# Strassen products of a feed-forward pair accumulate on in shared PSUM banks

### What is the reference?

```python
def rms_norm(x, g):
    xf = x.astype(jnp.float32)
    y = xf * lax.rsqrt(jnp.mean(xf * xf, axis=-1, keepdims=True) + EPS)
    return (y * g.astype(jnp.float32)).astype(x.dtype)

def swiglu_ffn(x, g, w_in, w_out):
    h = rms_norm(x, g)
    gate, up = jnp.split(h @ w_in, 2, axis=-1)
    return (jax.nn.silu(gate) * up) @ w_out

def trunk_layer(x, pe, mixer, ffn1, mix_g, merge_w, ffn2, ple):
    x = x + 0.5 * swiglu_ffn(x, *ffn1)
    ...
    x = x + 0.5 * swiglu_ffn(x, *ffn2)
    ...
```

### What does the change do?

The products of a pair are made in another order (S2 T2 and S3 T3 trade places) and go to three banks, not seven: products 1, 3, 5 and 7 to the third bank of the pair, 2 and 4 to the first, 6 to the second. A later product is added by the matmuls to what already stands in its bank. ScalarE copies the partial sums after products 1, 2 and 3 to SBUF, and TensorE waits for the copy before it goes on in that bank; VectorE makes three sums of a copy and a bank, and the fourth quarter is the third bank itself, which the sigmoid and the multiplications read from PSUM. A pair takes four places in the count of banks, not seven (one of them is skipped), and TensorE asks for all its banks before the first product.

```diff
-B11, T1, T3, T2, T4, B21, B22 = range(7)
-PAIR_ORDER = [(A11, B11), (S1, T1), (S3, T3), (S4, B22), (S2, T2), (A12, B21), (A22, T4)]
+B11, T1, T2, T3, T4, B21, B22 = range(7)
+PAIR_ORDER = [(A11, B11), (S1, T1), (S2, T2), (S4, B22), (S3, T3), (A12, B21), (A22, T4)]
+PAIR_BANK = [2, 0, 2, 0, 2, 1, 2]
+OPENS, LINKS, CLOSES = (0, 1, 5), (0, 1, 2, 4), {3: 1, 5: 1, 6: 2}
...
-E_PLAIN, E_PAIR, E_OUT = 4, 7, 16
+E_PLAIN, E_PAIR, E_OUT = 4, 4, 16
...
             def pair(group, e, slot, first=None):
+                sq = strassen_pair(2 * group + slot, group // FF_GROUPS)
+                pe.wait_ge(psum_free, e + 2 - (BANKS - 1))
                 for n, (block, operand) in enumerate(PAIR_ORDER):
                     if n < 4:
                         pe.wait_ge(pair_lo_done, 4 * (2 * group + slot) + n + 1)
...
-                    free_bank(At(e + n))
+                    if n in (2, 3, 4):
+                        pe.wait_ge(step_read, 3 * sq + n - 1)
+                    if n == 6:
+                        pe.wait_ge(corner_read, sq + 1)
                     for k in range(KH):
                         cols = slice(k * P, (k + 1) * P)
-                        mm = three(psum[:, (e + n) % BANKS, 0:HN],
+                        mm = three(psum[:, (e + PAIR_BANK[n]) % BANKS, 0:HN],
                                    (pair_hi[slot][:, block, cols], h2_hi[:, operand, k, :]),
-                                   (pair_lo[slot][:, block, cols], h2_lo[:, operand, k, :]), k == 0, k == KH - 1)
-                    mm.then_inc(psum_full, 1)
+                                   (pair_lo[slot][:, block, cols], h2_lo[:, operand, k, :]),
+                                   n in OPENS and k == 0, k == KH - 1, onto=n not in OPENS)
+                    if n in LINKS:
+                        mm.then_inc(step_full, 1)
+                    else:
+                        mm.then_inc(psum_full, CLOSES[n])
...
-            def first_product(e):
-                if e.base:
-                    act.wait_ge(psum_free, (e - 1).v)
-                act.wait_ge(psum_full, (e + 1).v)
-                act.activation(steps[:, 0, :], psum[:, e.mod(BANKS), 0:HN], ACT.Copy).then_inc(step_read, 1)
+            def copy_step(sq, e, step):
+                if step == 0:
+                    act.wait_ge(psum_free, (e - 2).v)
+                act.wait_ge(step_full, (sq.times(4) + step + 1).v)
+                act.activation(steps[:, step, :], psum[:, (e + PAIR_BANK[step]).mod(BANKS), 0:HN],
+                               ACT.Copy).then_inc(step_read, 1)
...
                     out_hi(act, group - 1, number, 0)
-                    first_product(e)
+                    copy_step(sq, e, 0)
                     out_hi(act, group - 1, number, 1)
+                    copy_step(sq, e, 1)
+                    copy_step(sq, e, 2)
...
                     block_hi(act, q + 2, number, group + 1, 0, 0)
-                    first_product(e + 23)
-                    for n in range(1, 4):
-                        block_hi(act, q + 2, number, group + 1, 0, n)
+                    for n in range(3):
+                        copy_step(sq + 1, e1, n)
+                        block_hi(act, q + 2, number, group + 1, 0, n + 1)
...
-            def first_quarters(sq, e, out):
-                dve.wait_ge(step_read, (sq + 1).v)
-                dve.wait_ge(psum_full, (e + 5).v)
-                dve.tensor_tensor(steps[:, 1, :], steps[:, 0, :], bank(e + 4), ALU.add).then_inc(psum_free, 1)
...
+            def quarters(sq, e, out):
+                dve.wait_ge(step_read, (sq.times(3) + 3).v)
+                dve.wait_ge(psum_full, (e + 1).v)
+                dve.tensor_tensor(quarter(out, 0), steps[:, 2, :], bank(e), ALU.add).then_inc(psum_free, 1)
+                dve.wait_ge(step_full, (sq.times(4) + 4).v)
+                dve.tensor_tensor(quarter(out, 1), steps[:, 1, :], bank(e + 2), ALU.add).then_inc(corner_read, 1)
+                dve.wait_ge(psum_full, (e + 2).v)
+                dve.tensor_tensor(quarter(out, 2), steps[:, 0, :], bank(e + 1), ALU.add).then_inc(psum_free, 1)
 
             def last_gate_part(last, number, e):
...
-                block_lo(dve, At(2 * last + 1), number, 1, 0)
-                quarters(sgroup.times(2), e, gate2, (True, False))
-                block_lo(dve, At(2 * last + 1), number, 1, 1)
-                quarters(sgroup.times(2), e, gate2, (False, True))
+                for n in range(2):
+                    block_lo(dve, At(2 * last + 1), number, 1, n)
+                quarters(sgroup.times(2), e, gate2)
...
+                    if n < 3:
+                        dve.tensor_tensor(quarter(gate2, n), quarter(gate2, n), quarter(prod2, n), ALU.mult).then_inc(gated, 1)
+                    else:
+                        dve.tensor_tensor(quarter(gate2, n), bank(e + 2), quarter(prod2, n), ALU.mult).then_inc(psum_free, 2)
...
```

More of the change, by code:

```diff
@@ L64 @@
 B_PIECES, T_PIECES = 2 * KH + KH, 4
-QUARTERS = [(1, 1), (0, 1), (0, 0), (1, 0)]
-QUARTER_FREE = [3, 5, 6, 7]
+QUARTERS = [(0, 1), (1, 1), (0, 0), (1, 0)]
 MERGE_OUT = [(0, 0), (0, 1), (1, 0), (1, 1), (0, 2), (1, 2)] + [(m, c) for m in range(2, KD) for c in range(NCH)]
 U_FFN = FF_GROUPS * 6
-E_PLAIN, E_PAIR, E_OUT = 4, 7, 16
+E_PLAIN, E_PAIR, E_OUT = 4, 4, 16
 OUT_SLOTS = {2: (1, 2), 1: (0, 1)}
@@ L470, in build @@
         out_lo_done = sem("out_lo_done")
+        step_full = sem("step_full")
         step_read = sem("step_read")
-        partial = sem("partial")
+        corner_read = sem("corner_read")
         sig2_done = sem("sig2_done")
@@ L705, in _, with three @@
         def _(pe):
-            def three(out, hi, lo, first, last, then=None):
+            def three(out, hi, lo, first, last, then=None, onto=False):
                 for n, (w, m) in enumerate(((hi[0], hi[1]), (hi[0], lo[1]), (lo[0], hi[1]))):
-                    mm = pe.matmul(out, w, m, start=first and n == 0, stop=last and n == 2)
+                    mm = pe.matmul(out, w, m, start=first and n == 0, stop=last and n == 2, skip_group_check=onto)
                     if then is not None and n == 0:
@@ L876, in pair @@
                         pe.wait_ge(pair_lo_done, 4 * (2 * group + slot) + n + 1)
-                    if first is not None and operand in (T1, T3, T2, T4):
+                    if first is not None and operand in (T1, T2, T3, T4):
                         pe.wait_ge(h2_lo_done, (B_PIECES + T_PIECES) * first + B_PIECES + operand)
-                    free_bank(At(e + n))
+                    if n in (2, 3, 4):
+                        pe.wait_ge(step_read, 3 * sq + n - 1)
+                    if n == 6:
+                        pe.wait_ge(corner_read, sq + 1)
                     for k in range(KH):
                         cols = slice(k * P, (k + 1) * P)
-                        mm = three(psum[:, (e + n) % BANKS, 0:HN],
+                        mm = three(psum[:, (e + PAIR_BANK[n]) % BANKS, 0:HN],
                                    (pair_hi[slot][:, block, cols], h2_hi[:, operand, k, :]),
-                                   (pair_lo[slot][:, block, cols], h2_lo[:, operand, k, :]), k == 0, k == KH - 1)
-                    mm.then_inc(psum_full, 1)
+                                   (pair_lo[slot][:, block, cols], h2_lo[:, operand, k, :]),
[4 more added lines that the diff above has]
+                        mm.then_inc(psum_full, CLOSES[n])
             def group_out(group, e, hi, lo, ahead=0):
@@ L913, in ffn @@
                         pair(g, ev, 0, number if i == 0 else None)
-                        group_out(g - 1, ev + 7, hid2_hi, hid2_lo)
-                        pair(g, ev + 23, 1)
+                        group_out(g - 1, ev + E_PAIR, hid2_hi, hid2_lo)
+                        pair(g, ev + E_PAIR + E_OUT, 1)
                     if t == 0:
@@ L919, in ffn @@
                     pair(last, ev, 0)
-                    pair(last, ev + 7, 1)
-                    group_out(last - 1, ev + 14, hid2_hi, hid2_lo, 2)
-                    group_out(last, ev + 30, last_hi, last_lo, 1)
+                    pair(last, ev + E_PAIR, 1)
+                    group_out(last - 1, ev + 2 * E_PAIR, hid2_hi, hid2_lo, 2)
+                    group_out(last, ev + 2 * E_PAIR + E_OUT, last_hi, last_lo, 1)
             def unit_products(q0, q1):
@@ L1189, in difference_hi @@
             def difference_hi(number, operand):
-                act.wait_ge(turned_t, 4 * number + operand)
+                act.wait_ge(turned_t, 4 * number + {T1: 1, T2: 3, T3: 4, T4: 4}[operand])
                 act.activation(h2_hi[:, operand, :, :], t_raw[:, operand - 1, :, :], ACT.Copy).then_inc(h2_hi_done, 1)
-            def first_product(e):
-                if e.base:
-                    act.wait_ge(psum_free, (e - 1).v)
-                act.wait_ge(psum_full, (e + 1).v)
-                act.activation(steps[:, 0, :], psum[:, e.mod(BANKS), 0:HN], ACT.Copy).then_inc(step_read, 1)
@@ L1200, in gate_sigmoid @@
-            def gate_sigmoid(group, e, n):
```

(132 more changed lines are left out.)

### What did one profiled run look like?

One profiled execution on the slowest core, in us unless ns is written; L12 is line 12 of the kernel. 1 busy time (PEld: TensorE's weight loads), 2 busy tenths in 40 slices (PEclk: granted clock), 3 DMA queues, 4 the chain that ended last, 5 costly groups with the idle time before them and its releaser, 6 DMA issues.

```text
span 2526.2 us, 46783 instructions
## 1 busy us (share of the span) xinstructions
PE 2483.7 (98%) x17978; PEld 2348.3 (93%) x17978; DVE 1853.0 (73%) x3437; ACT 1019.6 (40%) x1920; POOL 817.2 (32%) x628
## 2 busy tenths in 40 slices
PE   8999999999999999999999999999999999999999
PEld 8999999999998788788789989899999999999999
DVE  7888889888888776555443434598888898888874
ACT  5333444333345675556511111244343343333441
POOL 2555532555534000111100000136655135555320
PEclk9999999999999999999999999999999999999999
DMA  5222222222224111222121101122222222222212
GB/s 184 101 101 84 101 107 78 84 101 101 84 76 149 48 58 35 72 72 63 47 97 46 44 34 45 65 76 101 95 98 101 83 77 99 101 98 104 77 34 96
DMA packets 62137, 209.41 MB, mean 83 GB/s; under 512 B 8000, under 2 KB 10856, under 8 KB 61824
## 3 DMA queue, kind: packets, MB, share of 16 engines
q1 hardware_dynamic: 61696, 206.64, 23.2%
q10 hardware_dynamic: 256, 0.08, 0.0%
HBM read 192.11 MB, written 16.15 MB: 82 GB/s over the span
## 4 chain that ended last, share of the span: by engine, by line
PE 87%; DVE 9%; issue 2%; DMA 1%; ACT 1%; SPq 0%; DVEq 0%; ACTq 0%
PE psum L709 67%; PE psum L945 7%; PE psum L1109 5%; PE psum L975 2%; PE psum L1018 2%; PE psum L994 2%; DVE h_lo L1534 1%; PE psum L1036 1%; DMA other_raw<-w_units 1%; DVE w_lo L662 1%; DVE gate_lo L626 1%; ACT probs L1381 1%; DVE probs L1833 0%; DVE h_lo L1600 0%; DVE b_raw L1574 0%
## 5 line engine op out<-in xcount | busy, mean ns | idle before, releaser
L709 PE MATMUL psum<-hid_hi,w_hi 128*128 128x272 f32 (+2 forms) x1536 | 452.5, 295 | 1.8 <-DVE x L1678 1.8
L709 PE MATMUL psum<-hid_lo,w_hi 128*128 128x272 f32 (+2 forms) x1536 | 452.3, 294 | 0.0
L709 PE MATMUL psum<-hid_hi,w_lo 128*128 128x272 f32 (+2 forms) x1536 | 451.6, 294 | 0.0
L709 PE MATMUL psum<-h_hi,gate_hi 128*128 128x272 f32 x1216 | 356.0, 293 | 16.6 <-DVE steps L1633 13.4
L709 PE MATMUL psum<-h_hi,other_hi 128*128 128x272 f32 x1216 | 352.9, 290 | 3.3 <-DVE steps L1633 2.7
L709 PE MATMUL psum<-h_hi,gate_lo 128*128 128x272 f32 x1216 | 354.2, 291 | 0.0
L709 PE MATMUL psum<-h_lo,gate_hi 128*128 128x272 f32 x1216 | 352.4, 290 | 0.0
L709 PE MATMUL psum<-h_hi,other_lo 128*128 128x272 f32 x1216 | 352.1, 290 | 0.0
L709 PE MATMUL psum<-h_lo,other_hi 128*128 128x272 f32 x1216 | 350.7, 288 | 0.0
L2079 POOL TENSOR_TENSOR hid_lo<-prod,hid_hi 128x272 fp32r<-128x272 f32 x160 | 157.1, 1011 | 545.0 <-ACT hid_hi L1211 368.1
L1678 DVE SCALAR_TENSOR_TENSOR x<-psum,x 128x272 f32<-128x272 f32 x736 | 286.2, 429 | 33.2 <-PE psum L709 32.2
(11 more groups left out here) (238 smaller groups left out, 5516.5 us busy)
## 6 DMA issues: line engine op xcount, KB each, us to landing
w_raw<-w_units SPq DMA_DIRECT2D x149, 512.0 KB, 3.3
gate_raw<-w_units SPq DMA_DIRECT2D x88, 512.0 KB, 3.9
other_raw<-w_units SPq DMA_DIRECT2D x88, 512.0 KB, 4.0
x<-x_t SPq DMA_DIRECT2D x16, 272.0 KB, 6.9
x_saved<-x SPq DMA_DIRECT2D x8, 544.0 KB, 6.6
x<-x_saved SPq DMA_DIRECT2D x8, 544.0 KB, 8.6
f_keys<-f_cumulative SPq DMA_DIRECT2D x4, 1024.0 KB, 6.2
y_out<-x SPq DMA_DIRECT2D x7, 544.0 KB, 5.7
```

Source lines behind the costliest of these rows:

```text
L709: mm = pe.matmul(out, w, m, start=first and n == 0, stop=last and n == 2)
```

### How fast was the old version?

| | before |
|---|---|
| median of three runs | 2530.59 us (2525.28 to 2530.62) |
| span of the profiled execution | 2526.2 us |
| TensorE matmuls, busy | 2483.7 us (98%) |
| VectorE, busy | 1853.0 us (73%) |
| ScalarE, busy | 1019.6 us (40%) |
| GpSimd, busy | 817.2 us (32%) |

### Faster or slower?

Slower: a run takes 0.89% more time than it did.

| | before | changed |
|---|---|---|
| median | 2527.94 us (2522.36 to 2530.62, 4 runs) | 2549.67 us (2547.10 to 2551.65, 4 runs) |
| ratio to before | | 1.0089, 95% interval 1.0073 to 1.0105 |
| span of the profiled execution | 2526.2 us | 2545.3 us |
| VectorE, busy | 1853.0 us | 1723.2 us |
| ScalarE, busy | 1019.6 us | 1084.4 us |

The account below looks back on a forecast made before the run. The prediction took TensorE to bound the feed-forward stages, its matmuls unchanged. It added 20 us for the new bank wait and 6 us for the last groups, called about 25 us, giving 2554 us, range 2533 to 2566.

Parts of the forecast that it names:

- The new bank wait: Up pairs in the steady period: first product needs the output add four events back, not six; about 0.55 us per period, 20 us.
- relief on VectorE would not help the add: Steady period: the output add follows its TensorE event and weight splits, which the change does not move.
- The first pair of a pass gains nothing: First pair of a pass: product 3 waits for ScalarE's copy, done at 53.8; product 7 starts near 60 against 59.50.
- The last group of a pass loses 1 to 2 us each: Last group of a pass: two VectorE splits and two sums, not one and one, precede product 7; 6 us in the sum.
- the forecast's other way: Strongest rival: relieved VectorE runs the adds early enough, the 16.1 us of waits vanish, ending near 2516 us; faster given 0.13.

### Why the forecast came out

**The main cause.** The kernel became slower because TensorE, ahead of the first product of each up pair in the loop, waits for a bank that an output add frees too late. That wait costs 0.62 us in each of 36 periods, 22.3 us in all; the medians differ by 21.7 us, the two traces by 19.1, as the rest of the kernel wins 3.2 us. Three runs show it. With only the order of two weight splits on VectorE altered, so that the add in question is done in time, the changed kernel took 2525.5 us, level with the kernel before (0.9987 to 1.0006). With the banks turned, so that the first product needs a bank freed two events earlier, it took 2533.4 us. With the early wait alone put into the kernel before, that took 2543.4 us instead of 2527.4, and its up pairs lost 22.6 us. The shared banks, the copies and the links were there in the first two and absent in the third, so they are not the cause of this loss.

**Point by point.** The forecast was 2554 us, by three terms: 20, 0 and 6 us. They add up to 26 us, which on the 2530.59 us of the kernel before gives 2557; the forecast called it about 25 and stayed a little lower still. Measured were 2549.67 us.

*The new bank wait, about 0.55 us in 36 periods, 20 us:* right in place and cause, and 2 us too small. The forecast took the time at which the add ended in the kernel before, less the time at which TensorE could have begun (0.43 us in the period it read, 0.39 on average over the 36), and added 0.15 us from release to matmul. The second figure held: in the changed kernel the matmul starts 0.06 us after the add, and the one behind it 0.10 us later than usual. The add ends 0.46 us too late on average, not 0.39; that is the shortfall. That relief on VectorE would not help the add was right too. VectorE caught up with TensorE after the gate pair sooner than before, but from there it has to wait for the output tiles, and between the seventh add and the thirteenth stand three splits of 1.6 us. Those are slow because GpSimd adds weights at that time; VectorE and GpSimd in the second period of the changed kernel, and VectorE in its last group, with GpSimd idle:

```profile
102.94 1.67 DVE L628 TENSOR_TENSOR other_lo<-other_raw,other_hi 128x1024 fp32r<-128x1024 f32 x1
105.24 1.61 DVE L628 TENSOR_TENSOR other_lo<-other_raw,other_hi 128x1024 fp32r<-128x1024 f32 x1
...
102.24 1.30 POOL L671 TENSOR_TENSOR gate_raw<-gate_raw 128x512 f32<-128x512 f32 x1 [5.28 <-DMA gate_raw<-w_units]
103.61 2.15 POOL L673 TENSOR_TENSOR gate_raw<-gate_raw 128x512 f32<-128x512 f32 x1
...
366.17 2.36 DVE L628 TENSOR_TENSOR other_lo<-other_raw,other_hi 128x1024 fp32r<-128x1024 f32 x2
```

Two splits take 2.36 us with GpSimd idle and about 1.6 us each beside it, and a GpSimd sum goes from 1.3 to 2.15 us. The two engines take turns: all 101 splits of this size that start within such a sum end 1.08 to 1.09 us after the end of that sum, and the sums that start within a split end 1.13 to 1.16 us after the end of the split. The Trainium skill, "SBUF — State Buffer", section "Who interferes with whom", says that a VectorE instruction with two SBUF inputs contends with a GpSimd instruction that reads SBUF; the trace agrees, with both engines slowed. No run here took the GpSimd sums away, so how much of the 22 us that overlap accounts for stays open. An estimate from these rows: three splits of 1.2 us in place of 1.6 would have the add done 1.2 us sooner if the output tiles were ready, and it is 0.46 us late.

*The first pair of a pass gains nothing:* right in the sum (-0.8 us over four passes, its output tiles included), but by luck, and wrong in the way. The forecast had product 3 held by ScalarE's copy, which it is, and product 7 near 60 us. TensorE and the two that release it, in the first pass after the change:

```profile
48.68 0.40 PE L711 MATMUL psum<-h_hi,gate_hi 128*128 128x272 f32 x1 [2.67 <-DVE prod L1637]
53.82 0.36 PE L711 MATMUL psum<-h_hi,gate_hi 128*128 128x272 f32 x1 [1.84 <-ACT steps L1209]
...
48.19 0.78 DVE L1637 TENSOR_TENSOR prod<-psum,gate 128x272 f32<-128x272 f32 x2
...
53.30 0.38 ACT L1209 ACTIVATE steps<-psum 128x272 f32<-128x272 f32 x1
```

Product 1 was held as well, for 2.67 us, since the add four events back is there a multiplication of the plain group that VectorE reaches only at 48.19; and after the second wait TensorE ran at half its clock for a while (last section). Product 7 began at 61.46. Over the four passes the starts after waits came 1.9 us later in sum than before, and the stretches at half clock, which the forecast did not count, cost 2.7 us less: the first two passes lost 0.5 and 0.6 us, the last two won 0.9 and 1.0.

*The last group of a pass loses 1 to 2 us each, 6 us in the sum:* this step failed. Its gate pairs lost 2.0 us in the four passes, but its up pairs won 4.5 us, so that the group won 2.5. The forecast counted the two splits and two sums ahead of the seventh product of the gate pair and left the up pair as it was. In the first and the third pass of the kernel before, the up pair waits for VectorE's first sum, here in the first pass; in the changed kernel that wait is gone (1.6 us each), since VectorE has fewer sums to make before it.

```profile
373.48 0.39 PE L709 MATMUL psum<-h_hi,other_hi 128*128 128x272 f32 x1 [1.39 <-DVE steps L1633]
```

In the second pass the kernel before made the up pair without a wait, but began it at half clock, after a wait of 1.89 us in the gate pair; the changed kernel, after 1.39 us there, did not (1.2 us). By the traces, which lie 19.1 us apart, the sum of 25 us was thus 6 us high: 2 us too little in the first term, over 8 us too much in this one, and 1 us won in the first pairs, with the terms rounded down by 1. That the medians came out only 3 us under the sum is in part the spread of the runs: the profiled execution of the changed kernel was its fastest.

**Where VectorE's saving went.** TensorE had no gap in the steady periods before: from 85 to 350 us the kernel before shows no wait of TensorE at all. The saving had only the waits at the beginning and the end of the passes to win, 16.1 us (had they vanished, the forecast's other way, it would have ended near 2516 us), and gave them back there: ScalarE's copies (7.4 us), the multiplication ahead of the first pair (5.2) and the second quarter sum (4.7) hold TensorE at the same places. With the splits moved the kernel has 114.5 us less VectorE work than the kernel before (1738.5 against 1853.0 us) and the same time.

### What carries over to other kernels?

When a ring of buffers is given out in a new order, look for the latest release that the first user now needs, and put its time in the trace beside the time at which the waiting engine arrives: a release two events later made 0.62 us here in each round, on an engine that had no gap. An engine that is relieved gives nothing while the bottleneck keeps feeding it; what counts is the order of its queue between the event that feeds it and the release that the bottleneck waits for, and moving two instructions there gave back the whole loss. A wait costs more than the idle time that the profile shows: 0.75 us, where it showed 0.49.

### What did the runs show of the hardware?

After some of the longer waits TensorE ran for a while at its lower clock. Rows of the changed kernel give a stretch, its length, the busy time of the five engines, the granted clock (PEclk), and the DMA. The first two follow on the waits of 2.67 and 1.84 us in the first pass, the third on those of 1.38 and 1.85 us in the third pass:

```profile
54.50:58.00 3.50, 3.50 (x18) 3.50 (x17) 3.50 (x3) 2.02 (x6) 3.42 (x3) 0.52 0.36 123
58.00:62.00 4.00, 4.00 (x34) 4.00 (x33) 2.02 (x4) 1.69 (x3) 3.84 (x3) 1.00 0.00 0
...
1687.00:1690.00 3.00, 3.00 (x26) 3.00 (x26) 3.00 (x3) 2.29 (x6) 3.00 (x2) 1.00 0.02 5
```

In the first stretch TensorE was busy throughout and got through 18 matmuls in 3.50 us, in the second 34 in 4.00 us; their starts stood 0.227 us apart at 0.52 and 0.126 us at 1.00, the two levels of 1.2 and 2.4 GHz. Some fifteen matmuls were slow, about 1.5 us beyond the wait itself. The kernel before pays the same after its 2.85 us wait at 59.50, with a granted clock of 0.58 from 59 to 63 us:

```profile
59.00:63.00 4.00, 3.50 (x16) 3.53 (x17) 2.82 (x9) 1.21 (x4) 3.70 (x3) 0.58 0.00 0
```

The length of the wait alone does not decide it. In the changed kernel ScalarE's copy holds product 3 for 1.84 or 1.85 us in each of the four passes; in the first two a slow stretch followed, in the last two none. With the early wait alone put into the kernel before, waits of 2.67 and 1.37 us in the first pass were followed by none either. What decides it stays open. The Trainium skill, "TensorE: Matmul & The Clock Gate", section "What's actually happening", says that the clock has these two states only and that activity releases the higher one; the trace agrees, with 0.52 and 1.00 in these stretches. The waits of half a microsecond in the loop showed no such stretch, only a second start 0.10 us late.
